# Another PSUM bank for the sample products, and the token transposes moved ahead, in a mixture of experts

## What was changed

The right half of unit s goes to bank 6 instead of bank 2, in the gate and up products of all experts and in the down product (the first expert's combined unit stays in bank 2), and ScalarE's copies read it there. In `down`, TensorE waits for the copy of the last s of gate and up before its first unit (in place of a wait for a silu ahead of its second), and for the first sum of output rows before unit s. In VectorE's `rows_down`, `slots_turned(e + 1)`, which transposes the next expert's tokens, moves from behind the second sum of output rows to behind `own_weights(e, 2, 1)`, which is ahead of two sums of weight blocks and of that second sum of output rows.

```diff
--- before.py
+++ after.py
@@ -1787,7 +1787,7 @@
                 def last_units(names):
                     for name in names:
                         if name == "s":
-                            block_unit("gu_mm", 0, (5, True, xs1, b11), (2, True, xs2, b21))
+                            block_unit("gu_mm", 0, (5, True, xs1, b11), (6, True, xs2, b21))
                         elif name == "p4a":
                             if h == 0:
                                 wait("x_sum", 5 * e + 5)
@@ -1890,7 +1890,7 @@
                 block_unit("gu_mm", 0, (6, False, c22, W4), (3, False, XS4, d22))
                 wait("gu_sum", summed(0, 1, order, "c22b"))
                 block_unit("gu_mm", 1, (7, False, c22, W4), (4, False, XS4, d22))
-                block_unit("gu_mm", 0, (5, True, xs1, d11), (2, True, xs2, d21))
+                block_unit("gu_mm", 0, (5, True, xs1, d11), (6, True, xs2, d21))
 
             def down(e):
 
@@ -1898,8 +1898,8 @@
                 t1, t2 = W1[2], W2[2]
                 wait("w_in_2", 32 * e + 32)
                 wait("he_ready", e * HES + 2)
+                wait("gu_kept", kept(e, 1, 7))
                 unit("dn_mm", (6, True, a11, b11, a_cols), (6, True, a12, b21, a_cols))
-                wait("gate_silu", silu_done(e, 1, LATE, "c21b"))
                 unit("dn_mm", (7, True, a11, b11, b_cols), (7, True, a12, b21, b_cols))
                 wait("ht_sum", e * DHT + 2)
                 wait("wt_sum", w_summed(e, 2, -2))
@@ -1915,7 +1915,8 @@
                 wait("ht_sum", e * DHT + 5)
                 wait("dn_kept", e * DKEPTS + 4)
                 unit("dn_mm", (7, False, s3, t3, b_cols), (5, False, HSS, b22, (a_cols, b_cols)))
-                unit("dn_mm", (5, True, xs1, b11, (a_cols, b_cols)), (2, True, xs2, b21, (a_cols, b_cols)))
+                wait("y_out", e * DYS + 1)
+                unit("dn_mm", (5, True, xs1, b11, (a_cols, b_cols)), (6, True, xs2, b21, (a_cols, b_cols)))
                 wait("wt_sum", w_summed(e, 2, 2))
                 wait("y_out", e * DYS + 2)
                 unit("dn_mm", (6, False, a22, W4, a_cols), (3, False, HS4, b22, a_cols))
@@ -2300,7 +2301,7 @@
 
                 rows, side = (upper, lower) if n < 6 else (lower, upper)
                 act.wait_ge(sem["gu_mm"], unit_done(e, h, order, name))
-                act.activation(KEPT7[n][rows, :], PS[side, 6 + n % 2 if n < 6 else 2, 0:256], ACT.Copy).then_inc(sem["gu_kept"], 1)
+                act.activation(KEPT7[n][rows, :], PS[side, 6 + (n % 2 if n < 6 else 0), 0:256], ACT.Copy).then_inc(sem["gu_kept"], 1)
 
             def first_silu(e, h, order, n):
                 act.wait_ge(sem["gu_sum"], summed(e, h, order, "c11"))
@@ -2348,7 +2349,7 @@
                     rows, side = (upper, lower) if n < 6 else (lower, upper)
                     gate = gnow[upper, 2:3] if n == 6 else gnow[lower, 0:1] if n >= 4 else gnow[lower, 1:2]
                     act.wait_ge(sem["dn_mm"], e * DN + (MID.index(name) + 1))
-                    act.activation(KEPT7[n][rows, :], PS[side, 6 + n % 2 if n < 6 else 2, 0:256], ACT.Copy, scale=gate
+                    act.activation(KEPT7[n][rows, :], PS[side, 6 + (n % 2 if n < 6 else 0), 0:256], ACT.Copy, scale=gate
                                    ).then_inc(sem["dn_kept"], 1)
 
                 def row_out(dst, src, gate):
@@ -3429,11 +3430,11 @@
                 dve.wait_ge(sem["dn_mm"], e * DN + 2)
                 y_added(slice(0, 512), slice(6, 8), own, 0, upper)
                 own_weights(e, 2, 1)
+                slots_turned(e + 1)
                 dve.wait_ge(sem["dn_mm"], e * DN + 4)
                 next_weights(e, 2, 1)
                 next_weights(e, 2, 2, 0)
                 y_added(slice(512, 1024), slice(3, 5), swapped, 2, lower)
-                slots_turned(e + 1)
                 next_weights(e, 2, 2, 1)
                 dve.wait_ge(sem["dn_kept"], e * DKEPTS + 7)
                 dve.scalar_tensor_tensor(YS[lower, :], PS[lower, 5, 0:256], gnow[lower, 2:3], KEPT7[6][lower, :], ALU.mult, ALU.add
```

## The program it belongs to

```python
def expert_choice_ffn(h, w_router, w_gate, w_up, w_down):
    B, L, D = h.shape
    T = B * L
    xt = h.reshape(T, D)
    cap = EC_CAPACITY_FACTOR * T // N_EXPERTS      # 128 prompt rows, 32 sample rows
    aff = jax.nn.softmax((xt @ w_router).astype(F32), axis=-1)
    g, idx = lax.top_k(aff.T, cap)
    xe = xt[idx]
    he = jax.nn.silu(jnp.einsum('ecd,edf->ecf', xe, w_gate)) * jnp.einsum('ecd,edf->ecf', xe, w_up)
    ye = jnp.einsum('ecf,efd->ecd', he, w_down) * g[..., None].astype(h.dtype)
    y = jnp.zeros((T, D), h.dtype).at[idx.reshape(-1)].add(ye.reshape(-1, D))
    return y.reshape(B, L, D)
```

## Baseline

| | before |
|---|---|
| median of 3 runs | 2630.25 us |
| profiled execution | 2628.5 us, span 2626.7 us |
| granted TensorE clock | 0.991 of full speed, mean |
| TensorE busy | 2493.1 us, 95% |
| VectorE busy | 1535.4 us, 58% (9 tenths and more in the last ten slices but one) |
| ScalarE busy | 607.9 us, 23% |
| GpSimd busy | 628.3 us, 24% |

### Its profile

One profiled execution on the slowest core, in us unless ns is written; L12 is line 12 of the kernel. 1 busy time (PEld: TensorE's weight loads), 2 busy tenths in 40 slices (PEclk: granted clock), 3 DMA queues, 4 the chain that ended last, 5 costly groups with the idle time before them and its releaser, 6 DMA issues.

```text
span 2626.7 us, 48140 instructions
## 1 busy us (share of the span) xinstructions
PE 2493.1 (95%) x20391; PEld 1638.6 (62%) x20391; DVE 1535.4 (58%) x2092; ACT 607.9 (23%) x1431; POOL 628.3 (24%) x517
## 2 busy tenths in 40 slices
PE   7999899999989999999999999999999999999996
PEld 4554455755657777775567776454666666666664
DVE  5566825167775112133440044376998998998995
ACT  3120000144452110111211022122222222222223
POOL 0220103200000100123111002004455456446442
PEclk9999999999999999999999999999999999999998
DMA  5110302000000101112111300235878878878876
GB/s 163 33 52 0 94 24 63 3 1 17 1 25 25 49 25 36 37 64 112 32 33 33 128 33 29 108 132 192 317 271 284 290 270 285 290 271 286 289 271 246
DMA packets 193458, 322.51 MB, mean 123 GB/s; under 512 B 7166, under 2 KB 70995, under 8 KB 192628
## 3 DMA queue, kind: packets, MB, share of 16 engines
q1 hardware_dynamic: 184644, 297.87, 32.0%
q0 software_dynamic: 8624, 21.77, 3.5%
HBM read 293.40 MB, written 26.21 MB: 122 GB/s over the span
## 4 chain that ended last, share of the span: by engine, by line
PE 61%; issue 17%; POOL 11%; DVE 9%; ACT 2%; POOLq 0%; DMA 0%; SPq 0%; DVEq 0%; ACTq 0%
PE banks L981 24%; PE banks L1317 9%; PE banks L1177 5%; PE banks L1491 5%; PE banks L1406 5%; PE banks L1593 3%; POOL arena L924 3%; PE banks L1197 2%; PE banks L1253 2%; DVE arena L2643 2%; PE banks L1760 2%; POOL sample_residual_rows L940 1%; PE banks L999 1%; POOL arena L898 1%; POOL arena L886 1%
## 5 line engine op out<-in xcount | busy, mean ns | idle before, releaser
L981 PE MATMUL banks<-arena 128*128 128x512 f32 (+2 forms) x3086 | 788.0, 414 | 28.3 <-ACT arena L2004 7.9
L981 PEld LDWEIGHTS banks<-arena 128*128 128x128 f32 x3086 | 520.7, 192 | 306.5 <-issue 243.9
L1760 PE MATMUL banks<-arena 128*32 128x256 f32 x9120 | 503.0, 381 | 19.7 <-POOL arena L884 13.4
L788 POOL TENSOR_TENSOR arena<-arena 128x512 f32<-128x512 f32 (+2 forms) x124 | 184.4, 1501 | 1286.1 <-DMA arena<-in_w_br_hyena 566.7
L1760 PEld LDWEIGHTS banks<-arena 128*32 128x32 f32 x9120 | 355.3, 110 | 162.3 <-POOL arena L884 20.2
L3239 DVE TENSOR_TENSOR arena<-arena 128x1024 f32<-128x1024 f32 x278 | 361.2, 1317 | 5.4
L1747 PE MATMUL banks<-arena 128*32 128x256 f32 x4384 | 242.8, 379 | 22.6 <-DVE arena L3420 17.6
L1317 PE MATMUL banks<-arena 128*128 128x320 f32 x896 | 243.2, 432 | 0.5 <-ACT arena L2116 0.5
L1747 PEld LDWEIGHTS banks<-arena 128*32 128x32 f32 x4384 | 168.2, 110 | 97.0 <-DVE arena L3239 23.9
L1317 PEld LDWEIGHTS banks<-arena 128*128 128x128 f32 x896 | 169.8, 190 | 70.4 <-ACT arena L2116 1.0
L1177 PE MATMUL banks<-arena 128*128 128x512 f32 (+1 forms) x384 | 144.4, 526 | 2.5 <-DVE arena L2683 2.5
(11 more groups left out here) (310 smaller groups left out, 2380.2 us busy)
## 6 DMA issues: line engine op xcount, KB each, us to landing
arena<-in_w_exp_gate SPq DMA_DIRECT2D x32, 2048.0 KB, 9.8
arena<-in_w_exp_up SPq DMA_DIRECT2D x32, 2048.0 KB, 14.7
arena<-in_w_exp_down SPq DMA_DIRECT2D x32, 2048.0 KB
arena<-in_w_in SPq DMA_DIRECT2D x36, 512.0 KB, 4.2
arena<-in_x_prompt SPq DMA_DIRECT2D x8, 1024.0 KB, 8.5
arena<-in_w_xkv SPq DMA_DIRECT2D x4, 2048.0 KB, 8.4
out<-arena SPq DMA_DIRECT2D x10, 512.0 KB, 2.8
arena<-in_w_out SPq DMA_DIRECT2D x2, 2048.0 KB, 10.8
```

Of the source, the lines that this page charges most:

```text
L788: done.inc(pool.tensor_tensor(out, l, r, op))
L981: last = pe.matmul(out, l, r, start=(n == 0), stop=(n == len(pairs) - 1))
L1760: last = pe.matmul(PS[CS * o:CS * (o + 1), bank, 0:256], lhs, r[:, k, cols], start=(start and k == 0), stop=(k == 3), tile_position=(0, CS ...
```

## A guess before measuring

TensorE was taken to bound the expert hand-over, released by a gapless VectorE. Per expert, +2.54 us for the transposes less the 0.90 us wait gave +1.64, times 15 about +24 us: 2654 us, range 2643 to 2660.

## Measured

The edit cost 1.7% of the run time.

| | before | after |
|---|---|---|
| median | 2629.38 us (2626.01 to 2631.06, 4 runs) | 2673.71 us (2670.64 to 2679.41, 4 runs) |
| ratio | | 1.0173, 95% interval 1.0152 to 1.0193 |
| span of the profiled execution | 2626.7 us | 2673.5 us |
| granted TensorE clock, mean | 0.991 | 0.981 |
| TensorE busy | 2493.1 us | 2514.8 us |

The account below looks back on a forecast made before the run.

Parts of the forecast that it names:

- the direction: For the whole kernel: the change makes it slower, chance 0.92, against 0.05 for faster and 0.03 for the same.
- TensorE bounds the stage: At the expert hand-over: TensorE bounds the loop; VectorE, without a gap, releases it after 1.26 us idle.
- The transposes delay the second sum by 2.54 us: In VectorE's queue: transposes moved ahead make the second sum of output rows end 2.54 us later, near 1960.96.
- a rival, that the second sum hangs on something else and only the 0.90 us stop goes: At VectorE's second sum: moving the transposes costs nothing there; 14 x 0.90 gives about 2617 us; chance of faster 0.05.
- GpSimd's earlier start: In GpSimd's token sums: earlier tokens let them begin sooner, which helps remove TensorE's 0.90 us wait.
- The 0.90 us stop ahead of the next expert's third unit vanishes: On TensorE in the next expert: everything the third unit needs is ready before about 1968.1, saving 0.90 us.
- The last sum of output rows, which was to keep its place: On VectorE: the last sum of output rows, which ended at 1966.32 before, is not moved by the change.
- The new wait ahead of the down product (0.3 us by estimate): At the first down unit: TensorE waits some 0.3 us for ScalarE's copy, swallowed by the second sum's wait.
- TensorE's wait for the first sum of output rows: In the down product: this wait is met before TensorE gets there; no cost was given.
- pace of 1.76 us each: On TensorE behind the second sum's wait: four units at 1.76 us each (12.29 / 7) end near 1968.1.
- 1.64 us for each of 15 hand-overs: From expert to expert: net loss of +2.54 - 0.90 = +1.64 us, times 15 hand-overs, about +24 us.

## Afterwards

### Why the prediction was wrong: the direction held, the clock was missing from the sum

The main cause: VectorE transposes the next expert's tokens ahead of the second sum of output rows, for which TensorE already waited, and the longer idle time of TensorE then costs it the full clock as well. Of some 45 us, waits are about 25 and the half clock 20. Moving the transposes alone gives 2678.78 us against 2624.74 for the kernel before (ratio 1.0209, 95% interval 1.0191 to 1.0226), and changing the bank of the sample products alone gives 2626.68 us (ratio 1.0006, interval 0.9995 to 1.0016). The forecast was 2654 us with a range up to 2660; the kernel took 2673.71.

Point by point:

- *TensorE bounds the stage, VectorE works beside it without a gap and releases it at the second sum of output rows.* Right: the trace before shows no wait of VectorE from 1947 to 1978 us, around that sum. When TensorE was given up to 3.45 us of extra work inside that wait, it restarted at the same 16.08 us after the start of the down product. The wait is VectorE's alone.
- *The transposes delay the second sum by 2.54 us.* Right for the transposes (2.53 us in the trace after), but a term was missing. The earlier tokens let GpSimd start its token sums while VectorE still made a weight sum ahead of that second sum, and the weight sum went from 1.23 to 1.63 us. With the token sums held back until the second sum it took 1.23 us again, and TensorE's wait went from 3.78 to 3.38 us. The prediction named a rival, that the second sum hangs on something else and only the 0.90 us stop goes. The same rows rule it out: the sum did come later. The prediction named GpSimd's earlier start as a gain only, and didn't ask what would then run beside it. The GPSIMD Engine Reference of the Trainium skill, section Specifications, says that GpSimd shares its SBUF interfaces with VectorE and contends with VectorE instructions that have two SBUF inputs; the two operations here are a VectorE sum with two such inputs and GpSimd's sums. The trace agrees with 0.40 us on the 128x1024 sum, but the 128x2048 sum just ahead, also with two inputs and mostly beside a token sum, took 2.26 us against 2.29 before; there the token sum was the longer one, 2.68 us against 1.62.
- *The 0.90 us stop ahead of the next expert's third unit vanishes.* Right, and worth slightly more. Counted from start to start, the two units and the stop took 4.56 us before (1962.02 to 1966.58) and two units without a stop take 3.45, so 1.11 us came back. The last sum of output rows, which was to keep its place, ended 22.33 us after the start of the down product instead of 21.31, because VectorE waited 1.30 us for the slowed units of TensorE; the third unit of the next expert came later still, so this cost nothing.
- *The new wait ahead of the down product (0.3 us by estimate) is swallowed by the wait behind it.* Right: 0.38 us, and with the bank change alone the wait for the second sum shrank from 1.26 to 0.87 us, so that the distance from expert to expert stayed at 49.60 us.
- *TensorE's wait for the first sum of output rows is met before it gets there.* Right: that sum ends at 1956.38, and the seven down units run without a stop from 1948.86 for 12.29 us.
- *The units behind the wait keep their pace of 1.76 us each, so the sum is 1.64 us for each of 15 hand-overs, 24 us in all.* This is the step that failed: the pace. The waits alone come to 2.53 + 0.40 - 1.11 = 1.82 us, and the traces show 1.81 (51.40 - 49.59). But in 13 of the 14 experts 1 to 14 there was 1.33 to 1.69 us on top, 20 us in all, because the two units behind the wait ran partly at a granted clock of 0.50 and took 4.78 to 5.14 us from start to start instead of 3.45. The sum had nothing for this loss. The prediction took the pace of 1.76 us a unit from rows in which TensorE had hardly rested, and used it behind an idle time three times as long.

The account of the 46.8 us between the two profiled spans: 14 times 1.81 us are 25.3 us of waits, 20.0 us are the clock, and the first expert adds 2.2 us (there TensorE hadn't waited for the second sum at all, and now waits 2.80 us). That is 47.5 us. The first down product also began 0.2 us earlier, and the stretch behind the fourteenth expert is some 0.4 us shorter than this count.

That the clock and not some contention slowed the two units is shown by the kernel with two extra TensorE units in the wait. Up to the end of the two units VectorE and GpSimd worked as in the changed kernel, the idle time was 0.34 us, the granted clock stayed at 1.00, the two units took 3.45 us from start to start in every expert, where the changed kernel has up to 5.14, and the kernel took 2655.2 us (ratio to before 1.0113, interval 1.0094 to 1.0132). Without the clock's share, then, the loss is about 30 us, near the 24 us of the forecast; the 0.40 us stretch that it lacked and the 0.21 us that the vanished stop was worth beyond its 0.90 partly cancel. TensorE: Matmul & The Clock Gate of the Trainium skill, section What's actually happening, says that the granted clock has only two states, half and full; the stretches of this trace agree, with 0.50 in a stretch wholly inside the dip, 1.00 outside, and values between only where a stretch holds an edge. The section HAM oscillation — how this bites in real kernels of the same page of the Trainium skill describes a loop in which the wait for a DMA between bursts of matmuls costs the clock again in every round. The trace agrees in kind only: 13 of 14 rounds lost it, 20.0 us in all, with a wait of 3.78 us for VectorE.

Left open: what decides, at equal idle time, which expert pays. With 3.38 us of idle time 8 of 14 paid, with 2.06 us 2 of 14. The share rises with the idle time over these kernels, which also differ in the work between the waits, and more isn't shown. Whether later token sums help the whole kernel isn't shown by the times, as the interval of that kernel (1.0134 to 1.0176) overlaps that of the change (1.0152 to 1.0193); its profiled execution is 8.8 us shorter from the first expert's down product on.

### What to carry to other kernels

Before an operation is moved ahead on an engine that has no gaps, look for the semaphore that this engine raises next and that the bounding engine already waits for: the whole length of what is moved goes on top of that wait, while the stop that it is to remove may be smaller (here 2.53 us paid and 1.11 won). When a wait of TensorE grows, add to the sum what the matmuls behind it may lose to the clock (here 1.5 us each time behind 3.78 us of idle time, nothing behind 1.26), and look at the granted clock of that stretch rather than at the mean of the span. A wait that lies ahead of a longer one on the same engine costs nothing; a third engine released earlier may slow the one that releases it.

### What the runs showed of the hardware that was not expected

- The granted clock can fall before TensorE resumes or after. In one expert of the changed kernel the idle time (1961 to 1965 us) and the first microsecond of work have 1.00, and only the next stretches 0.63 and 0.50; the two units took 5.13 us from start to start. In the next expert it was 0.50 already in the last 0.4 us of idle time (2017.60 to 2018.00), and they took 4.85 us. A look at the gap alone, or at the first microsecond behind it, isn't enough.
- The same idle time cost the clock in some experts and not in others, and more of them paid behind a longer one: 0 of 14 behind 1.26 us of idle time, 2 behind 2.06, 8 behind 3.38, 13 behind 3.78, 14 behind 4.17. At fixed idle time it also followed a pattern over the experts. With 3.38 us, two experts in a row lost about 2.8 and 1.5 us and the next two nothing, again and again.
- The kernel got faster by giving TensorE more to do. With 64 useless matmuls in each expert's wait the span went from 2673.5 to 2655.9 us.
- A VectorE sum with two inputs of 128x1024 took 1.63 us instead of 1.23 with GpSimd's two-input sums beside it, and one of GpSimd's sums (128x256) took 2.68 us, where its like takes 1.62 in the kernel before. A VectorE sum of 128x2048 beside that longer one wasn't stretched (2.26 against 2.29 us).
